# Order of the first channel block of a gated merge, with four buffers instead of two for gates and gated products

### What is the reference?

```python
gate_a = jax.nn.sigmoid(proj[..., GA_OFF:GF_OFF])
gate_f = jax.nn.sigmoid(proj[..., GF_OFF:IN_WIDTH])
...
y_attn = jnp.einsum('bse,ed->bsd', attn, w_attn_out)
y_four = jnp.einsum('bse,ed->bsd', _fourier_mix(u_f), w_fourier_out)

merged = gate_a * y_attn + gate_f * y_four
return jnp.einsum('bsd,de->bse', merged, w_out)
```

### What was edited?

A generator `merge_order` gives the parts in the order in which TensorE, ScalarE and VectorE take them. In block 0 it is the Fourier parts of all four tiles, then the attention parts of all four; in blocks 1 to 7 it is tile by tile, attention part and Fourier part. TensorE now takes gate and y of a part one right behind the other. Its waits for the Fourier side stand behind the first Fourier gate, those for `wao` and `d_attn` behind the first attention gate. `gts` and `t12` have a buffer for each of the four tiles. The fourier stage, the loads of `nyq` and all other stages are as they were.

```diff
--- before.py
+++ after.py
@@ -210,8 +210,8 @@
     dftb = [at("dftb%d" % i, (139008, 147200, 180064, 168480)[i], BF16, [8, 512]) for i in range(4)]
 
     wg = at("wg", 118464, BF16, [4, 8, 128])
-    gts = at("gts", 126656, BF16, [2, 2, 512])
-    t12 = at("t12", 130752, F32, [2, 2, 512])
+    gts = at("gts", 126656, BF16, [4, 2, 512])
+    t12 = at("t12", 134848, F32, [4, 2, 512])
     mergedT = at("mergedT", 180064, BF16, [8, S])
 
     row = at("row", 17856, F32, [NROW, D])
@@ -269,6 +269,19 @@
     LAST_PV = (11, 7, 0)
 
     MSL = ((0, 128), (128, 256), (256, 260))
+
+    def merge_order():
+
+
+        for dc in range(8):
+            if dc == 0:
+                for af in (1, 0):
+                    for tq in range(4):
+                        yield dc, tq, af
+            else:
+                for tq in range(4):
+                    for af in range(2):
+                        yield dc, tq, af
 
     def cs512(tq):
         return slice(tq * 512, (tq + 1) * 512)
@@ -463,30 +476,29 @@
             ins.then_inc(f_mm.sem, f_mm.tick(key))
 
         def merge(s):
-            pe.wait_ge(wao_in.sem, wao_in.at(s))
-            pe.wait_ge(wfo_in.sem, wfo_in.at(s))
-            pe.wait_ge(d_attn.sem, d_attn.at((s, 3, 7)))
-            for dc in range(8):
-                pe.wait_ge(wg_in[dc % 2].sem, wg_in[dc % 2].at((s, dc)))
-                for tq in range(4):
-                    for af in range(2):
-                        key = (s, dc, tq, af)
-                        bk = take(("gate",) + key, (a_gate, key))
-                        for kc in range(8):
-                            ins = pe.matmul(bk[:, :], wg[:, 2 * (dc % 2) + af, kc, :], xT[:, kc, cs512(tq)],
-                                            start=kc == 0, stop=kc == 7)
-                        ins.then_inc(gate_mm.sem, gate_mm.tick(key))
-                    if dc == 0 and tq == 0:
-                        pe.wait_ge(d_reft.sem, d_reft.at((s, 1, 1)))
-                        pe.wait_ge(a_four.sem, a_four.at((s, "n")))
-                        pe.wait_ge(nyq_in.sem, nyq_in.at(s))
-                    for af, (w, y) in enumerate(((wao, attnT), (wfo, reft))):
-                        key = (s, dc, tq, af)
-                        bk = take(("y",) + key, (d_y, key))
-                        for j in range(4):
-                            ins = pe.matmul(bk[:, :], w[:, j, dc * 128:(dc + 1) * 128], y[:, j, cs512(tq)],
-                                            start=j == 0, stop=j == 3)
-                        ins.then_inc(y_mm.sem, y_mm.tick(key))
+            for dc, tq, af in merge_order():
+                key = (s, dc, tq, af)
+                if tq == 0:
+                    pe.wait_ge(wg_in[dc % 2].sem, wg_in[dc % 2].at((s, dc)))
+                bk = take(("gate",) + key, (a_gate, key))
+                for kc in range(8):
+                    ins = pe.matmul(bk[:, :], wg[:, 2 * (dc % 2) + af, kc, :], xT[:, kc, cs512(tq)],
+                                    start=kc == 0, stop=kc == 7)
+                ins.then_inc(gate_mm.sem, gate_mm.tick(key))
+                if key == (s, 0, 0, 1):
+                    pe.wait_ge(wfo_in.sem, wfo_in.at(s))
+                    pe.wait_ge(d_reft.sem, d_reft.at((s, 1, 1)))
+                    pe.wait_ge(a_four.sem, a_four.at((s, "n")))
+                    pe.wait_ge(nyq_in.sem, nyq_in.at(s))
+                if key == (s, 0, 0, 0):
+                    pe.wait_ge(wao_in.sem, wao_in.at(s))
+                    pe.wait_ge(d_attn.sem, d_attn.at((s, 3, 7)))
+                w, y = ((wao, attnT), (wfo, reft))[af]
+                bk = take(("y",) + key, (d_y, key))
+                for j in range(4):
+                    ins = pe.matmul(bk[:, :], w[:, j, dc * 128:(dc + 1) * 128], y[:, j, cs512(tq)],
+                                    start=j == 0, stop=j == 3)
+                ins.then_inc(y_mm.sem, y_mm.tick(key))
 
         def mix(s, tt, b=None):
             tok = slice(tt * 128, (tt + 1) * 128)
@@ -702,16 +714,13 @@
             copy(reft[:, 3, H:H + 1], bk[:, 1:2], a_four, (s, "n"))
 
         def merge(s):
-            for dc in range(8):
-                for tq in range(4):
-                    n = dc * 4 + tq
-                    for af in range(2):
-                        key = (s, dc, tq, af)
-                        act.wait_ge(gate_mm.sem, gate_mm.at(key))
-                        if n >= 2:
-                            act.wait_ge(d_y.sem, d_y.at((s, (n - 2) // 4, (n - 2) % 4, af)))
-                        act.activation(out=gts[:, n % 2, af, :], in_=bank[place[("gate",) + key]][:, :],
-                                       func=AF.Sigmoid).then_inc(a_gate.sem, a_gate.tick(key))
+            for dc, tq, af in merge_order():
+                key = (s, dc, tq, af)
+                act.wait_ge(gate_mm.sem, gate_mm.at(key))
+                if dc > 0:
+                    act.wait_ge(d_y.sem, d_y.at((s, dc - 1, tq, af)))
+                act.activation(out=gts[:, tq, af, :], in_=bank[place[("gate",) + key]][:, :],
+                               func=AF.Sigmoid).then_inc(a_gate.sem, a_gate.tick(key))
 
         def norm(s, tt):
             act.wait_ge(d_st.sem, d_st.at((s, 1, tt, "n")))
@@ -927,17 +936,16 @@
                 product(s, 3, n)
 
         def merge(s):
-            for dc in range(8):
-                for tq in range(4):
-                    n = (dc * 4 + tq) % 2
-                    for af in range(2):
-                        key = (s, dc, tq, af)
-                        dve.wait_ge(y_mm.sem, y_mm.at(key))
-                        dve.wait_ge(a_gate.sem, a_gate.at(key))
-                        dve.tensor_tensor(out=t12[:, n, af, :], in0=bank[place[("y",) + key]][:, :],
-                                          in1=gts[:, n, af, :], op=ALU.mult).then_inc(d_y.sem, d_y.tick(key))
+            for dc, tq, af in merge_order():
+                key = (s, dc, tq, af)
+                dve.wait_ge(y_mm.sem, y_mm.at(key))
+                dve.wait_ge(a_gate.sem, a_gate.at(key))
+                dve.tensor_tensor(out=t12[:, tq, af, :], in0=bank[place[("y",) + key]][:, :],
+                                  in1=gts[:, tq, af, :], op=ALU.mult).then_inc(d_y.sem, d_y.tick(key))
+                if af == (0 if dc == 0 else 1):
+                    dve.wait_ge(d_y.sem, d_y.at((s, dc, tq, 0)))
                     dve.wait_ge(d_y.sem, d_y.at((s, dc, tq, 1)))
-                    dve.tensor_tensor(out=mergedT[:, dc, cs512(tq)], in0=t12[:, n, 0, :], in1=t12[:, n, 1, :],
+                    dve.tensor_tensor(out=mergedT[:, dc, cs512(tq)], in0=t12[:, tq, 0, :], in1=t12[:, tq, 1, :],
                                       op=ALU.add).then_inc(d_y.sem, d_y.tick((s, dc, tq, "m")))
 
         def stats(s, ln, tt, sb, halves):
@@ -1071,7 +1079,7 @@
             if dc == 0:
                 pool.wait_ge(f_mm.sem, f_mm.at((s, "ab", 7, 1)))
             if dc >= 2:
-                pool.wait_ge(gate_mm.sem, gate_mm.at((s, dc - 2, 3, 1)))
+                pool.wait_ge(gate_mm.sem, gate_mm.at((s, dc - 2, 3, 0 if dc == 2 else 1)))
             b = 2 * (dc % 2)
             pool.dma_start(out=wg[:, b:b + 2], in_=wg_d.rearrange("(a c) p k n -> c p a k n", a=2)[dc]
                            ).then_inc(wg_in[dc % 2].sem, wg_in[dc % 2].tick((s, dc), 16))
```

### Where does the old version spend its time?

How to read it: one execution, slowest core, us unless ns; L and a number is a source line. 1 busy time by engine, 2 the same in 40 slices (tenths; PEclk the granted TensorE clock), 3 DMA queues, 4 the chain that set the end, 5 groups by cost and what they waited for, 6 DMA issues and landing times.

```text
span 2385.3 us, 33114 instructions; the slowest of 8 cores (2355.6 to 2385.3 us)
## 1 busy us (share of the span) xinstructions
PE 2145.2 (90%) x11282; PEld 1053.1 (44%) x11282; DVE 1069.2 (45%) x1841; ACT 737.2 (31%) x1306; POOL 320.8 (13%) x266
## 2 busy tenths in 40 slices
PE   0799899879979999999958999988998899999997
PEld 0545445434434444444424555553444444444443
DVE  0223566544344545454232237774344455454533
ACT  0354555312222132222203445542222322222220
POOL 0000000000030503223020000000000332230402
PEclk9999999989989999999978999999999999999999
DMA  9544571554645162633437102225113425435152
GB/s 131 140 56 51 77 96 36 130 119 80 89 140 213 60 258 71 221 133 132 151 108 179 18 10 46 46 82 142 28 27 124 178 88 206 147 124 201 65 201 82
DMA packets 55876, 267.48 MB, mean 112 GB/s; under 512 B 10322, under 2 KB 10450, under 8 KB 35804
## 3 DMA queue, kind: packets, MB, share of 16 engines
q1 hardware_dynamic: 42116, 209.26, 25.0%
q0 software_dynamic: 13600, 56.10, 16.3%
HBM read 304.36 MB, written 35.92 MB: 143 GB/s over the span
## 4 chain that ended last, share of the span: by engine, by line
PE 79%; DMA 8%; DVE 5%; another core or an unknown queue 3%; issue 2%; POOL 1%; ACT 1%; SPq 0%; DVEq 0%; POOLq 0%; ACTq 0%
PE bank L527 17%; PE bank L522 15%; PE bank L330 13%; PE bank L476 9%; PE bank L318 7%; PE bank L487 5%; PE bank L497 4%; DMA wup<-wup_s 3%; PE bank L411 2%; PE bank L387 2%; DMA rbc<-rden_s 2%; PE bank L303 1%; DVE st L946 1%; PE bank L508 1%
## 5 line engine op out<-in xcount | busy, mean ns | idle before, releaser
L522 PE MATMUL bank<-h1T,wup 128*128 128x512 bf16 x2048 | 459.4, 387 | 27.3 <-DMA wup<-wup_s 23.4
L527 PE MATMUL bank<-wdn,hidT 128*128 128x512 bf16 x2048 | 447.2, 379 | 0.0
L330 PE MATMUL bank<-xT,wqk 128*128 128x512 bf16 x1536 | 359.6, 382 | 0.0
L522 PEld LDWEIGHTS bank<-h1T,wup 128*128 128x128 bf16 x2048 | 202.6, 99 | 283.0 <-issue 53.8
L1018 DVE TENSOR_SCALAR rr<-bank,pvec 128x512 f32<-128x512 f32 x256 | 191.0, 750 | 267.8 <-PE bank L522 266.3
L527 PEld LDWEIGHTS bank<-wdn,hidT 128*128 128x128 bf16 x2048 | 200.4, 98 | 236.2
L748 ACT ACTIVATE hidT<-rr 128x512 bf16<-128x512 f32 x256 | 161.3, 630 | 308.0 <-DVE rr L1018 307.6
L476 PE MATMUL bank<-xT,wg 128*128 128x512 bf16 x1024 | 234.4, 382 | 23.2 <-DVE attnT L855 23.2
L330 PEld LDWEIGHTS bank<-xT,wqk 128*128 128x128 bf16 x1536 | 141.9, 98 | 175.5 <-issue 19.5
L823 DVE TENSOR_TENSOR acc<-bank,acc 65x512 f32<-65x512 f32 (+2 forms) x154 | 128.8, 871 | 141.2 <-PE bank L411 140.7
L318 PE MATMUL bank<-wv,xT 128*128 128x512 bf16 x768 | 180.7, 386 | 6.5 <-DMA wv<-wv 6.2
(11 more groups left out here) (93 smaller groups left out, 1867.1 us busy)
## 6 DMA issues: line engine op xcount, KB each, us to landing
wup<-wup_s SPq DMA_DIRECT2D x64, 1024.0 KB, 5.9
wdn<-wdn_s SPq DMA_DIRECT2D x64, 1024.0 KB, 7.6
xs<-x SPq DMA_DIRECT2D x32, 512.0 KB, 5.0
row<-x SPq DMA_DIRECT2D x32, 512.0 KB, 7.1
out<-row SPq DMA_DIRECT2D x32, 512.0 KB, 2.7
wqk<-wqk POOLq DMA_DIRECT2D x24, 512.0 KB, 6.4
wup_s<-wup POOLq DMA_DIRECT2D x8, 1024.0 KB, 16.1
rbc<-rden_s SPq DMA_DIRECT2D x32, 256.0 KB, 4.8
```

Source lines behind the costliest of these rows:

```text
L330: ins = pe.matmul(bk[:, :], wqk[:, k % 2, which, dc, :], xT[:, dc, cs512(tq)], start=dc == 0, stop=dc == 7)
L522: ins = pe.matmul(bk[:, :], wup[:, n % 2, dc, j * 128:(j + 1) * 128], h1T[:, dc, :], start=dc == 0, stop=dc == 7)
L527: return pe.matmul(bk[:, :], hidT[:, fc, sub * 128:(sub + 1) * 128], wdn[(8 * tq + 4 * half + fc // 8) % 5][:, fc % 8, :], start=fc == 0, ...
```

### How fast was the old version?

| | before |
|---|---|
| median of 3 runs | 2398.59 us (2388.94 to 2399.35) |
| the profiled execution | 2386.85 us |
| its span, slowest core | 2385.3 us (cores 2355.6 to 2385.3) |
| TensorE matmul busy | 2145.2 us, 90% |
| VectorE busy | 1069.2 us, 45% |
| ScalarE busy | 737.2 us, 31% |
| chain that ended last, by engine | PE 79%, DMA 8%, DVE 5% |

### Did it help?

New time over old: 1.0028, so close to no change.

The changed kernel takes 2402.30 us (median of 20 runs) beside 2398.97 us for the kernel before. The ratio is 1.0028, with a 95% interval of 1.0016 to 1.0041: 6.7 us slower, somewhere between 4 and 10. The profiled execution took 2398.76 us.

What follows compares the result with a forecast made beforehand. TensorE was taken as the bound, its 23.2 us wait for attnT not won. Resuming 3.2 us later with 1.7 us less work loses 1.5 us per sequence, 3 us for two, giving 2401 us, range 2390 to 2409.

Steps and rivals of the forecast that it cites:

- The sum for the merge: First merge: TensorE resumes 3.2 us later with 1.7 us less work; net 1.5 us lost per sequence, 3 us for two.
- the slow start: First 16 gate matmuls after TensorE's idle time: 5.05 us against 3.45 us later, expected to be paid again.
- The landing of the transfers: Start of the first merge: the nyq transfers TensorE waits for land between 496.1 and 499.8 us, taken as 498.
- Four buffers remove no wait that the chain shows: Merge: having four buffers was expected to win no time, as the chain shows no wait they remove.
- the other stages keep their time: Outside the start of the merge: the other blocks keep their work, and the sum adds nothing for them.
- The way forecast for a much slower end: Merge: longer slowness after idling plus small waits in 64 tiles, some 15 us, to 2414 us; over 0.5% slower, chance 0.06.

### Why was the prediction right, and where it fell short?

**What was forecast.** Hardly any change: 2401 us, 3 us over the time before, within 2390 to 2409, with 0.89 on less than 0.5% either way. Measured were 2402.30 us and a ratio of 1.0028, in a second timing 1.0035: slower, inside 0.5%, and 6.7 to 8.4 us instead of 3. That 2401 lies so close to 2402.30 is partly luck: the forecast started from 2398.59 us, the median of three runs, and the usual time of the kernel before is 2393.23 us, so its start was some 5 us too high and its loss some 4 us too small.

**The main cause** is a wait that the change left alone. ScalarE makes its last copies into `nyq` and `reft` only after the last product into `attnT`; the transfers of `nyq` follow, and y of the Fourier part needs them. Taking the Fourier parts first thus moves one gate, 1.73 us of work, into the idle time, and puts the transfers on the path, where they had run under the first two gates. TensorE resumed 3.1 to 3.2 us after the last product instead of 0.4 to 0.7, on every core and in both sequences, and the two merges grew by 2.6 us in one trace and 2.4 in another. With ScalarE's wait taken away and the transfers issued right behind its copies, the same Fourier-first order took 0.9956 of the time before (0.9940 to 0.9972), and the two merges shortened by 13.5 us. With Fourier-first undone alone, they shortened by 3.2 us, though the ratio of the whole kernel was 1.0011 (0.9992 to 1.0031): in the merge, one gate moved into the idle time pays as long as the attention part comes next. Of the 6.7 us measured, this cause accounts for the 2.6 us that the merges grew by.

**The sum for the merge was right.** It said that TensorE resumes 3.2 us later with 1.7 us less to do, and pays the slow start again: 1.5 us lost in each sequence. Measured were 1.3 and 1.2 us. The resumption comes 2.7 us later (the old one was itself 0.4 us behind the last product), less 1.73 for the gate, and the slow start lasted on average 0.6 us longer (4.2 against 3.6), worth about half of that. This last term isn't clear of scatter: with the wait for `attnT` put back ahead of the first gate, which left the merges as long as before, the slow start averaged 4.0 us. During it matmuls start every 0.43 us, and the granted clock is 0.50 to 0.51, the lower level of 1.2 GHz. The Trainium skill, in "TensorE: Matmul & The Clock Gate", section "Wait — 56ns, not 53.3ns?", gives 426.7 ns from start to start for 512 columns on the cold array and 215.7 ns once warm. This case agrees with both: 0.43 us there, and 3.45 us for 16 matmuls, or 216 ns, later.

**The landing of the transfers** was taken as 498 us between bounds of 496.1 and 499.8, 3.0 us after the first issue. Measured in the changed kernel: 2.66 us from the first issue to TensorE's start, of which the chain puts 1.80 us on the transfer. The Trainium skill, in "DMA: Bandwidth & Descriptors", section "Anatomy of one DMA — SWDGE (gpsimd) path", names about 2.0 us of fixed cost for a transfer issued by GpSimd; these were issued by SyncE and came near it.

**"Four buffers remove no wait that the chain shows"** held. With the attention part first and the wait for `attnT` ahead of the first gate, the four buffers and the new order of gate and y left the two merges together within 0.1 us and the ratio at 1.0009 (0.9985 to 1.0032).

**The step that failed** is that the other stages keep their time. The sum ended at the merge. The stretch from there to the MLP's first matmul, which the sum put at no change, became 1.7 us longer over both sequences, 2.0 in a second trace, nearly all of it in sequence 1, and in sequence 1 the granted clock was 0.79 to 0.80 instead of 0.82. TensorE is idle for 12 to 13 us of the 33 to 34 there, its waits make 1.2 of the 1.6 us more in sequence 1, and the clock fell in another place: before it was low in the first 32 matmuls on four of the eight cores, after on none, and on the core compared it was low instead in the transposes and matmuls behind the next wait. The way forecast for a much slower end, a longer slow start and small waits in each of the 64 tiles from the new order, together 15 us, didn't come: TensorE shows no wait over 0.16 us in the merge besides the one at its start, and the slow start grew by 0.6 us on average.

**What stays open.** Merge and the stretch behind it make 4.3 to 4.5 us of the 6.7 to 8.4 measured; the remaining 2 to 4 us weren't placed, and lie within the scatter of the other stages between two traces. That the clock falls elsewhere was seen in one trace of the kernel before and two of the changed one; why is open. That it follows from the moved gate is argued, not shown: in five traces with the gate in the idle time the stretch is 1.1 to 2.0 us longer than before, in the one with the wait for `attnT` first it is 0.3 us longer. Three of the five don't have TensorE waiting for late transfers of `nyq`, so those aren't its cause.

### What carries over to other kernels?

Before work is reordered to fill an idle stretch, follow every wait of the work that is moved up, on the other engines too: here it needed a copy and a transfer that hung on the very event which ended the idle time. A transfer that costs nothing because it runs under work can come onto the path when that work is moved ahead. And when a change moves TensorE by a few microseconds, stages with short idle times behind it may, as these traces suggest, give or take one or two more through the clock; a difference of 0.1% can't be summed from the changed stage alone.

### What did the runs show of the hardware that had not been expected?

TensorE's low clock after an idle time of 8 to 17 us lasted from 2.5 to 5.9 us, for the same kernel and the same place on different cores. Two small transfers of `nyq`, 8 KB each, let TensorE start 2.6 to 2.7 us after their issue when nothing stood right ahead of them, but 5.0 to 6.6 us after it, over the eight cores, when they followed four 256 KB broadcasts on SyncE's queue. Issuing the two took SyncE 1.1 us. Issued from ScalarE they took 1.5 to 3.3 us in sequence 0, with y 3.0 to 6.1 us after the first issue, but 1.0 us in sequence 1, with y 2.5 us after it; what held them up in sequence 0 is open.
